# A hybrid decoder step on one core: weights first on SyncE's queue, the quotient in SBUF, tanh gates, and the prompt's mask and forget bias added by VectorE

### Which function is being tuned?

```python
h = rmsnorm(x, g_mix); z = h @ w_in + b_in            # q, k, v, gates, ...
# A, attention, 8 heads x 64: scores + forget bias, future keys masked
s = q @ k.T / 8 + cum[t] - cum[s];  s = where(s <= t, s, -inf);  ya = softmax(s) @ v
# B, mLSTM, 4 heads x 128: h_t = num / max(|den|, exp(-m));  ym = sigmoid(mo) * rmsnorm(h_t)
# C, short convolution: yc = cb * dwconv3(cc * cx)
x += (sigmoid(ga) * (ya @ w_oa) + sigmoid(gm) * (ym @ w_om) + sigmoid(gc) * (yc @ w_oc)) @ w_o
x += (silu(dwconv3(h2 @ w_a) + b_fconv) * (h2 @ w_b)) @ w_down        # h2 = rmsnorm(x)
x += sigmoid(rmsnorm(x) @ w_ple_gate) * (p @ w_ple);  y = rmsnorm(x)
```

### What was edited?

SP issues `load(c)` ahead of the steps, which are now those of job c-3, and the numbers of the steps at which SP works are moved accordingly; the first two key groups become steps of their own, the state is loaded under two semaphores, and its stores start a step earlier. A new step 0 spreads the eight forget rows into SBUF (`cumb`); the steps up to the prompt stand one later. DVE adds the forget row and the mask to q.k on its way to SBUF (`sc`), and maximum and exponential read that. Gates are tanh(z / 2), with halved biases, used as (tanh + 1), and the factor 1/2 is applied at a later product. In `finish_head` the numerator is copied by ACT to SBUF, and the quotient is taken there; PE waits for that copy and for the denominator. `gbias` is cleared by POOL; semaphores are merged; `mixA` has one buffer; the map of SBUF is new. PE's step 31 of the memory stage waits for one semaphore in place of two. The core of the diff:

```diff
-PROMPT0 = 3
+PROMPT0 = 4
 SAMPLE0 = 41
 MEM0 = 76
-XT0 = 116
+XT0 = 119
...
                         sp.dma_start(lpast[:, b, j, :], d["cache_logf"][bass.ds(page[b * PAGES + j], 1), :, 0, :].rearrange("a s h -> (a s) h")).then_inc(lpast_in, 16)
+            def first_keys():
                 sp.wait_ge(qblk_ready, AH + 1)
                 sp.wait_ge(scores_done, 4 * AH)
-                for b2 in range(2):
-                    page_rows("cache_k", kp[b2], kp_in[b2], b2)
+                page_rows("cache_k", kp[0], kp_in[0], 0)
             def before(step):
-                if step == 2:
+                if step == 3:
                     tokens_out()
-                if step == 36:
+                if step == 33:
                     past_rows_in()
-                if step == SAMPLE0 + 3:
+                if step == 35:
+                    first_keys()
+                if step == 38:
+                    page_rows("cache_k", kp[1], kp_in[1], 1)
+                if step == SAMPLE0 + 1:
                     sp.wait_ge(pv_done, 4 * AH)
                     for b2 in range(2):
                         page_rows("cache_v", vp[:, b2], vp_in[b2], b2)
                 q, p = step - SAMPLE0, (step - SAMPLE0) // 8 + 1
                 if 0 <= q and p < NBATCH // 2:
-                    if q % 8 == 2:
+                    if q % 8 == 1:
                         sp.wait_ge(ktr_done, 8 * (p - 1) + 4)
                         page_rows("cache_k", kp[0], kp_in[0], 2 * p)
-                    if q % 8 == 4:
+                    if q % 8 == 3:
                         sp.wait_ge(ktr_done, 8 * (p - 1) + 8)
                         page_rows("cache_k", kp[1], kp_in[1], 2 * p + 1)
-                if q % 8 == 0 and 8 <= q < 32:
-                    p = q // 8
+                if q % 8 == 7 and 0 <= q < 24:
+                    p = q // 8 + 1
                     sp.wait_ge(spv_done, p)
                     for b2 in range(2):
                         page_rows("cache_v", vp[:, b2], vp_in[b2], 2 * p + b2)
...
+                if r == 20:
                     sp.wait_ge(mpv_done, 4 * MH)
                     sp.wait_ge(cp_done, 2)
                     sp.wait_ge(qs_ready, 1)
                     for b in range(NBATCH):
-                        sp.dma_start(c_st[:, b], d["state_mlstm_C"][b, 0].rearrange("h v k -> v h k")).then_inc(c_in, 16)
+                        sp.dma_start(c_st[:, b], d["state_mlstm_C"][b, 0].rearrange("h v k -> v h k")).then_inc(c_in[b // 4], 16)
                     sp.wait_ge(cp_copied, 2)
...
                     sp.wait_ge(cnew_ready, b + 1)
                     sp.dma_start(d["C_s"][b, 0].rearrange("h v k -> v h k"), c_st[:, b]).then_inc(c_store, 16)
                 if r == 33:
                     sp.wait_ge(n_new_ready, 1)
                     sp.dma_start(d["n_s"].rearrange("b l h e -> b (l h e)"), n0[:]).then_inc(outs, 16)
-                if step == XT0 - 2:
...
                     sp.dma_start(xs2[0:TS, QB, :], d["x_sample"].rearrange("b t n -> (b t) n")).then_inc(xs2_in, 16)
...
-                for step in STEP_OF.get(c - 2, ()):
+                load(c)
+                for step in STEP_OF.get(c - 3, ()):
                     before(step)
-                load(c)
                 if c == 5:
                     sp.dma_start(c_rows[:], d["state_conv"].rearrange("b l r c -> (b l r) c")).then_inc(conv_rows_in, 16)
...
                         act.wait_ge(gemm_done, c - 1)
                     act.activation(w_hi[:, c % 2, 0:kt, :], raw[:, c % 3, 0:kt, :], ACT.Copy).then_inc(hi_ready, 1)
-            def biased(c, dst, col, func=ACT.Identity):
+            def biased(c, dst, col, func=ACT.Identity, scale=1.0):
                 act.wait_ge(gemm_done, c + 1)
-                act.activation(halves(dst), acc(c % 2), func, bias=cols1[:, col:col + 1]).then_inc(psum_free[c % 2], 1)
+                act.activation(halves(dst), acc(c % 2), func, bias=cols1[:, col:col + 1], scale=scale).then_inc(psum_free[c % 2], 1)
...
-                    biased(c, gateC[:, i % 2, :], BG + 2 * KD + i, ACT.Sigmoid)
+                    biased(c, gateC[:, i % 2, :], BG + 2 * KD + i, ACT.Tanh, 0.5)
...
-                if n in (0, 1, 2):
-                    if n == 0:
+                if n == 0:
+                    for h in range(AH):
+                        act.wait_ge(cumb_done, h + 1)
+                        act.activation(cumb[h // 4][:, h % 4, :], psum[:, 4 + h % 4, :], ACT.Copy).then_inc(cumb_ready, 1)
+                if n in (1, 2, 3):
+                    if n == 1:
                         act.wait_ge(small_done, 1)
                         act.activation(lf_tok[:, 0:QB, :], psum[:, 7, 0:QB * AH].rearrange("p (b h) -> p b h", b=QB), ACT.Copy)
                         act.activation(lf_tok[0:TS, QB, :], psum[0:TS, 7, QB * AH:TB * AH], ACT.Copy).then_inc(small_ready, 1)
-                    for w in ((0, 1, 2), (3, 4, 5, 6), (7, 8, 9))[n]:
+                    for w in ((0, 1, 2), (3, 4, 5, 6), (7, 8, 9))[n - 1]:
                         b = w % TB
                         rows = TS if b == QB else P
                         act.wait_ge(tok_done, w + 1)
...
                         act.wait_ge(tok_out, 16 * TB)
                     if t >= 4:
                         act.wait_ge(rinv_ready, t - 3)
-                    act.activation(probs[:, h % 2, o:o + P * (b + 1)], psum[:, 4 + t % 2, 0:P * (b + 1)], ACT.Exp,
+                    act.activation(probs[:, h % 2, o:o + P * (b + 1)], sc[:, t % 2, 0:P * (b + 1)], ACT.Exp,
                                    bias=nmax[:, t % 4:t % 4 + 1], accum_out=rsum[:, t % 4:t % 4 + 1]).then_inc(exp_done, 1)
...
+                h, rest = divmod(r - 10, 3)
+                if rest == 0 and 0 <= h < MH:
+                    act.wait_ge(mpv_done, 4 * (h + 1))
+                    act.activation(h_t[:, h, 0:TP], psum[:, 6, :], ACT.Copy).then_inc(num_out, 1)
                 if r == 20:
...
+            def forget_rows():
+                pe.wait_ge(cum_ready, 1)
+                for h in range(AH):
+                    if h >= 4:
+                        pe.wait_ge(cumb_ready, h - 3)
+                    elif h == 0:
+                        pe.wait_ge(act_step, 1)
+                    pe.matmul(psum[:, 4 + h % 4, :], pick(AH, h), ncum[:, 0:TP], start=True, stop=True).then_inc(cumb_done, 1)
             def tokens(n):
...
                     if t >= 2:
-                        pe.wait_ge(exp_done, t - 1)
-                    pe.matmul(psum[:, bank, 0:w], qk_a[r, f, b * P:b * P + P], qk_a[r, WT + f, 0:w], start=True, stop=False)
-                    pe.matmul(psum[:, bank, w - P:w], ident, c_future, start=False, stop=False)
-                    pe.matmul(psum[:, bank, 0:w], pick(AH, h), ncum[:, 0:w], start=False, stop=True).then_inc(scores_done, 1)
+                        pe.wait_ge(sc_ready, t - 1)
+                    pe.matmul(psum[:, bank, 0:w], qk_a[r, f, b * P:b * P + P], qk_a[r, WT + f, 0:w], start=True, stop=True).then_inc(scores_done, 1)
...
                     if h and j == 0:
-                        pe.wait_ge(h_ready, h)
+                        pe.wait_ge(num_out, h)
+                        pe.wait_ge(den_out, h)
...
-            dve.memset(gbias[:], 0.0).then_inc(gzero, 1)
             dve.wait_ge(cols_done, 1)
-            dve.tensor_copy(cols1[:], psum[:, 4, 0:ROWS1]).then_inc(cols_ready, 1)
+            link(dve.tensor_copy(cols1[:], psum[:, 4, 0:ROWS1]))
+            dve.tensor_scalar(cols1[:, BO:BO + WT], cols1[:, BO:BO + WT], 0.5, None, ALU.mult)
+            dve.tensor_scalar(cols1[:, GMH:GMH + WT], cols1[:, GMH:GMH + WT], 0.5, None, ALU.mult)
+            dve.tensor_scalar(cols1[:, BG:BG + 3 * KD], cols1[:, BG:BG + 3 * KD], 0.5, None, ALU.mult).then_inc(cols_ready, 1)
...
                     h, b = unit(t)
+                    w = P * (b + 1)
                     dve.wait_ge(scores_done, t + 1)
-                    if t >= 4:
-                        dve.wait_ge(exp_done, t - 3)
-                    dve.tensor_reduce(nmax[:, t % 4:t % 4 + 1], psum[:, 4 + t % 2, 0:P * (b + 1)], AX_X, ALU.max, negate=True).then_inc(nmax_ready, 1)
+                    if t >= 2:
+                        dve.wait_ge(exp_done, t - 1)
+                    if t == 0:
+                        dve.wait_ge(cumb_ready, AH)
+                    dve.tensor_tensor(sc[:, t % 2, 0:w], psum[:, 4 + t % 2, 0:w], cumb[h // 4][:, h % 4, 0:w], ALU.add).then_inc(sc_ready, 1)
+                    dve.wait_ge(sc_ready, t + 1)
+                    link(dve.tensor_tensor(sc[:, t % 2, w - P:w], sc[:, t % 2, w - P:w], c("future_keys"), ALU.add))
+                    dve.tensor_reduce(nmax[:, t % 4:t % 4 + 1], sc[:, t % 2, 0:w], AX_X, ALU.max, negate=True).then_inc(nmax_ready, 1)
                 m = t - 1
...
                 link(dve.scalar_tensor_tensor(e, psum[:, 7, :], -1.0, e, ALU.mult, ALU.max))
-                link(dve.tensor_tensor(e, psum[:, 7, :], e, ALU.max))
```

(43 more changed lines are left out.)

100 lines of the change are left out of this document (54 added, 46 removed).

### Where does the old version spend its time?

How to read it: one execution, slowest core, us unless ns; L and a number is a source line. 1 busy time by engine, 2 the same in 40 slices (tenths; PEclk the granted TensorE clock), 3 DMA queues, 4 the chain that set the end, 5 groups by cost and what they waited for, 6 DMA issues and landing times.

```text
span 1660.3 us, 21709 instructions
## 1 busy us (share of the span) xinstructions
PE 1433.7 (86%) x9211; PEld 1255.5 (76%) x9211; DVE 603.3 (36%) x779; ACT 446.6 (27%) x738; POOL 490.7 (30%) x278
## 2 busy tenths in 40 slices
PE   4799999991987777988786969879999999999795
PEld 3798777671665455668675969869999999999794
DVE  2300222210000100032551642667773377155765
ACT  2233332430212212224333313123222222122331
POOL 2332433330211111112112322335343333333540
PEclk9899999996999888979988979989999999999897
DMA  5267432133354252224224463322232223222221
GB/s 126 25 86 113 53 43 40 31 34 86 108 90 107 64 89 77 34 36 39 39 32 94 84 90 71 101 64 65 78 89 79 88 79 87 81 86 71 70 64 62
DMA packets 198079, 118.49 MB, mean 71 GB/s; under 512 B 13377, under 2 KB 186697, under 8 KB 197820
## 3 DMA queue, kind: packets, MB, share of 16 engines
q1 hardware_dynamic: 194326, 115.81, 34.2%
q10 hardware_dynamic: 3656, 1.29, 0.3%
HBM read 109.72 MB, written 7.35 MB: 71 GB/s over the span
## 4 chain that ended last, share of the span: by engine, by line
PE 69%; DMA 10%; DVE 6%; ACT 5%; SPq 4%; issue 3%; POOL 2%; ACTq 1%; DVEq 0%
PE psum L1032 18%; PE psum L1033 17%; PE psum L1037 17%; DMA raw<-in_w_in 9%; PE psum L1189 2%; PE psum L1144 2%; SPq L457 1%; PE psum L1090 1%; PE psum L1092 1%; PE psum L1110 1%; DVE hn L1439 1%; POOL a_lo L594 1%; PE psum L1135 1%; SPq L477 1%; SPq L481 1%
## 5 line engine op out<-in xcount | busy, mean ns | idle before, releaser
L587 POOL TENSOR_TENSOR w_lo<-raw,w_hi 128x1024 fp32r<-128x1024 f32 (+3 forms) x180 | 393.8, 2189 | 1005.7 <-ACT w_hi L708 1005.5
L1032 PE MATMUL psum<-a_hi,w_hi 128*128 128x288 f32 x1760 | 499.9, 309 | 9.3 <-ACT gateM L713 7.3
L1033 PE MATMUL psum<-a_lo,w_hi 128*128 128x288 f32 x1760 | 485.1, 300 | 0.0
L1032 PEld LDWEIGHTS psum<-a_hi,w_hi 128*128 128x128 f32 x1760 | 341.5, 194 | 34.6 <-issue 25.3
L708 ACT ACTIVATE w_hi<-raw 128x1024 fp32r<-128x1024 f32 (+3 forms) x180 | 173.3, 964 | 637.5 <-PE psum L1037 331.5
L1033 PEld LDWEIGHTS psum<-a_lo,w_hi 128*128 128x128 f32 x1760 | 341.4, 194 | 2.8 <-issue 2.8
L1037 PE MATMUL psum<-a_hi,w_lo 128*128 128x288 f32 x1760 | 269.7, 295 | 0.0
L1037 PEld LDWEIGHTS psum<-a_hi,w_lo 128*128 128x128 f32 x1760 | 246.4, 188 | 0.1
L1032 PE MATMUL psum<-hid_hi,w_hi 128*128 128x288 f32 x352 | 95.3, 296 | 1.5 <-ACT w_hi L708 1.5
L1033 PE MATMUL psum<-hid_lo,w_hi 128*128 128x288 f32 x352 | 95.3, 295 | 0.0
L1678 DVE SCALAR_TENSOR_TENSOR y_f<-u_f,cols,y_f 128x512 f32<-128x512 f32 x44 | 74.2, 1686 | 1.6
(11 more groups left out here) (385 smaller groups left out, 1999.9 us busy)
## 6 DMA issues: line engine op xcount, KB each, us to landing
raw<-in_w_in SPq DMA_DIRECT2D x64, 512.0 KB, 8.4
raw<-in_w_up SPq DMA_DIRECT2D x44, 512.0 KB, 3.8
kp<-in_cache_k SPq DMA_DIRECT2D x32, 256.0 KB, 3.5
vp<-in_cache_v SPq DMA_DIRECT2D x32, 256.0 KB, 4.3
raw<-in_w_down SPq DMA_DIRECT2D x16, 512.0 KB, 4.0
xs<-in_x_prompt SPq DMA_DIRECT2D x8, 512.0 KB, 9.6
raw<-in_w_o SPq DMA_DIRECT2D x8, 512.0 KB, 4.1
raw<-in_w_ple_gate SPq DMA_DIRECT2D x8, 512.0 KB, 4.1
```

What stands on the lines that cost most here:

```text
L587: pool.tensor_tensor(w_lo[:, c % 3, 0:kt, :], raw[:, c % 3, 0:kt, :], w_hi[:, c % 2, 0:kt, :].bitcast(F32), ALU.subtract).then_inc(lo_read ...
L1032: pe.matmul(dst, w_hi[:, slot, k, :], xhi[:, at_tile[k], cols], start=(k == 0), stop=False)
L1033: pe.matmul(dst, w_hi[:, slot, k, :], xlo[:, at_tile[k], cols], start=False, stop=False)
```

### How long did it take before?

| | before |
|---|---|
| timed runs | 1668.41, 1675.43 (median), 1676.34 us |
| profiled execution | 1662.07 us, its span 1660.3 us |
| PE busy | 1433.7 us (86%) |
| DVE, ACT, POOL busy | 603.3, 446.6, 490.7 us |
| mean granted PE clock | 0.928 of full |
| data moved | 118.49 MB, 71 GB/s |

### What did the forecast say?

TensorE, busy 86% of the span, bounds the kernel through its work, waits and clock. Terms sum to -131.8 from the profiled 1662.07 us, giving 1530.3; times 1.0080 for the median, 1543; range 1512 to 1598.

### Did it help?

The edit saved 7.2% of the run time.

| | before | after |
|---|---|---|
| timed runs, median (lowest to highest) | 1671.92 us (1662.1 to 1676.34, 4 runs) | 1548.55 us (1546.06 to 1559.49, 4 runs) |
| ratio, 95% interval | | 0.9282 (0.9219 to 0.9345) |
| profiled execution | 1662.07 us | 1548.66 us |
| mean granted PE clock | 0.928 | 0.943 |
| table loads on ACT in the trace | 41 | 16 |

The account below looks back on a forecast made before the run.

Parts of the forecast that it names:

- the case of 0.57: Main case for the whole kernel: the summed terms hold, from about 1514 to 1562 us, chance 0.57.
- the stated terms: Unknowns in the bounds: clock in C (+14, -12), E's clock (+5), forget_rows (-3, +3), the slack of A (+4).
- A: Prompt attention: two matmuls fewer per unit, less the new step's eight picks at 11.8 us; -30.1 us.
- the small dips give 4 back: Prompt attention: PE's small idle and clock losses shrink by 4 us, as the scores' banks come free earlier.
- B: PE's 34.4 us wait for pt at 381: key DMAs leave, value loads stay; -5 us, some 27 remain.
- its 1.9: Prompt units stand one step later, so 1.9 us more of their work slides behind the load wait of B.
- C: Sample attention: weights first removes waits for kt_s and ls, -48.8 us, and regains 14 of clock; -62.8.
- D: Tanh for sigmoid: two table loads leave PE's waits for the output at 704 and 773; -2.6 us.
- E: mLSTM heads: three waits for h_t go, -12.3 us, and 5.1 of low clock behind them; -17.4.
- F: State load: weights go ahead of state DMAs, so the 13.05 us wait shrinks to 0.8; with clock, -14.5.
- pages in collision with weights: Rival, sample attention: pages and weights share one queue, half of waits and clock stays; +33 us, 1576; chance 0.20.
- DVE as the bound: Rival, prompt: DVE's longer chain holds up the score bank; +30 us or twice that, 1573 to 1604; chance 0.08.

### Why was the prediction right, and where not?

Forecast 1543 with 1512 to 1598, measured 1548.55; the case of 0.57 came true, within its own range of 1514 to 1562. The hit flatters the sum, though: against the profiled execution it gave 1530.3, and 1548.66 was measured, 18.4 more. The factor of 1.0080 between that execution and the median did not carry over: the changed kernel's profiled execution is at its median. That the factor's 12.7 us made up for two thirds of the sum's 18.4 is luck. The bounds do not add up either: the stated terms, put on 1543, give 1528 to 1569, and the lower end of 1514 comes only from 1530.3. The measured time lies inside both. Forecast by terms:

- **A (-30.1, measured -19.8): the step that failed.** The prices of mask and pick held: busy PE time fell by 32.8 us in jobs 16 to 31, where most units stand. What was missed is in the other terms. Moved transfers were weighed for pages alone; the token stores were not in the sum at all, though they too were moved, behind load 16. They brought a wait of 6.7 where 3.4 of small waits had stood. The picks took 9.9, less than the 11.8 that were taken, but the clock fell under them and stayed low behind them: over jobs 12 to 16, 0.86 of 53.15 us, it is 7.4 us short, in part inside that wait. And "the small dips give 4 back" was wrong: 5.1 us more of them, 2.6 of which is the wait for yc_lo.
- **B (-5, measured +0.2).** That the 27 us would stand was right (29.1). The idle time fell by 2.5 (6.6 less 1.7 forecast), but 2.8 us of PE work moved in with the later unit: A had booked its 1.9 as a gain, as if it were hidden by the wait, and it was not.
- **C and D (-65.4, measured -66.3).** Of the nine waits one of 2.5 us for ls was left; idle time fell by 50.6, and the clock gave 15.7 back of which 14 were taken. Undoing the order and doing it alone show the cause. D was probably undersized: 2.6, while sigmoid costs 9.8 in the changed kernel, up to 3.9 of it perhaps scatter. That table loads are less hidden once the waits for weights are gone would explain it, but is not shown: tanh alone in the kernel before was not tried, so what D was worth there stays open.
- **E (-17.4, measured -21.6)**: right in kind, undersized by the clock (8.0 instead of 5.1).
- **F (-14.5, measured -9.3).** Weights first took the wait for e_all from 13.0 to 1.1 us; and of the 2.3 forecast for the clock 0.5 came. What is late next is the state itself, 3.2 us, which the prediction did not name:

```profile
775.68 0.37 SPq L453 DMA_DIRECT2D raw<-in_w_in  x1
776.16 12.02 SPq L529 DMA_DIRECT2D c_st<-in_state_mlstm_C  x8
...
789.18 0.66 PE L1305 MATMUL psum<-cst,c_st 128*128 128x128 f32 x4 [3.21 <-DMA c_st<-in_state_mlstm_C]
```

Of the rivals, pages in collision with weights did not occur (no kp or vp among the waits), DVE as the bound came true only in small, and the timelines at 291 show how: the addition ended with POOL's operation. The Trainium skill's rule ("SBUF — State Buffer", "Who interferes with whom"), that a VectorE instruction with two SBUF inputs contends with a GpSimd instruction that reads SBUF, agrees with these rows. What the Trainium skill says of a drain with each table load ("ScalarE: Activation LUTs", "What ACT_TABLE_LOAD costs") shows in no row here as idle time: with sigmoid back in the changed kernel, the 15 loads ahead of outputs stand at 1283 ns with 0.3 us idle in all, as in the earlier trace rows.

### What carries over to other kernels?

Of a queue that one engine issues in order, write down each moved item and who waits for it: here stores moved behind a load brought a new wait of 6.7 us. In a kernel whose path waits for weights, try them ahead of other transfers, and spread setup work (register loads, small transfers) over the steps before it is needed, or it becomes one block on the path: the 29 us that the change left were SP's own issue time. A short wait of PE can cost more than its length by the lower clock behind it: when the quotient was put back, 11.0 us of waits and 7.6 us of clock.

### What was not expected of the hardware?

The changed kernel's times scatter by 14 us, and a part has a visible cause. The last operation of `memory_rows`, with both inputs in SBUF, takes 0.21 us in the profiled execution of after:

```profile
643.58 0.21 DVE L1579 TENSOR_TENSOR rows_m<-m,rows_m 4x64 f32<-4x64 f32 x1
```

```profile
643.60 2.40 POOL L595 TENSOR_TENSOR w_lo<-raw,w_hi 128x1024 fp32r<-128x1024 f32 x1 [7.28 <-ACT w_hi L716]
```

and 2.24 us in that of the kernel without the mask's addition, where POOL had started first:

```profile
642.39 2.24 DVE L1578 TENSOR_TENSOR rows_m<-m,rows_m 4x64 f32<-4x64 f32 x1
```

```profile
641.78 2.78 POOL L595 TENSOR_TENSOR w_lo<-raw,w_hi 128x1024 fp32r<-128x1024 f32 x1 [6.66 <-ACT w_hi L716]
```

So 2 us hang on what POOL is doing when the operation starts, and PE's wait there is 5.3 instead of 3.3 us. Jobs 52 to 60 took 84.2 in the one and 89.5 in the other, though, and that is the clock, with PE busy without a gap. The kernel without the mask's addition, then, for the same work, the one with the token copies moved (whose wait is 5.3 as well, and whose stretch took 83.1):

```profile
660.00:670.00 10.00, 10.00 (x50) 8.22 (x49) 0.04 (x1) 1.20 (x2) 0.00 (x0) 0.67 0.28 31
670.00:680.00 10.00, 10.00 (x62) 9.98 (x62) 0.66 (x4) 4.71 (x12) 1.33 (x1) 0.70 0.09 26
```

```profile
658.00:668.00 10.00, 10.00 (x79) 9.21 (x78) 0.86 (x5) 3.14 (x10) 0.00 (x0) 1.00 0.31 33
668.00:678.00 10.00, 10.00 (x81) 9.98 (x81) 3.42 (x4) 4.39 (x8) 3.70 (x2) 1.00 0.43 42
```

The clock fell again and again in the one and not in the other. What decides that was not found. The order of DVE and POOL doesn't, since both had the long wait; with sigmoid the wait was the short one, 3.3, and the stretch took 88.1. Over the eleven traces of the changed kernel and its variants it took 83.1 to 84.2 in four and 86.2 to 89.6 in seven. So a difference of up to 6 us between single traces says nothing where it lies in this stretch.
